# A transformer block's first projection in three fp32r passes, with its load, modulation and norm in one block

## The diff under test

The three blocks become one, `stage_first`. The modulation weights come transposed, as 96 rows of 1024 per partition, two rows to a load of 1 MB: one DVE multiply with accumulation against the broadcast condition gives 128 modulation values, with no part for TensorE. The projection splits its operands: ScalarE makes the upper parts, GpSimd the lower parts, and TensorE makes three fp32r passes over 56 chunks (8 of them 256 columns wide, the rest 512). The order of the weights changes, with the values last. Attention's first three tables are loaded into two slots of the weight ring during the last item. Dots are spread over the chunks by a table, `DOTS_AT`.

```diff
@@ class Modulation (its removed lines are in the listing above)
-    SLOTS, SUMS, BANK = 3, 3, 5
+    EARLY, QUARTERS, NEEDED = 8, 96, 16
+    def __init__(self, core, st, conds, early, later):
+        self.core, self.conds, self.early, self.later = core, conds, early, later
...
+    def place(self, n):
+        if n < self.EARLY:
+            return self.early[n], self.early_loaded[n], 16
+        n -= self.EARLY
+        return self.later[n % len(self.later)], self.later_loaded[n % len(self.later)], 16 * (n // len(self.later) + 1)
+    def load(self, sp, n):
+        to, loaded, _ = self.place(n)
+        sp.dma_start(to, self.core.dram["ada_rows"][n, :, :]).then_inc(loaded, 16)
+    def dot(self, dve, q):
+        n, f = divmod(q, 2)
+        rows, loaded, count = self.place(n)
+        if f == 0:
+            dve.wait_ge(loaded, count)
+        row = rows[:, f * D:f * D + D]
+        dve.scalar_tensor_tensor(out=row, in0=row, scalar=1.0, in1=self.conds[q // 48], op0=ALU.mult, op1=ALU.mult,
+                                 accum_out=self.core.mod[:, q:q + 1]).then_inc(self.dotted, 1)
     def finish(self, dve, lo, hi, norms):
...
+        dve.wait_ge(self.dotted, hi)
...
@@ stage_load, stage_front and stage_shifted removed; stage_first new
+def stage_first(core, zr, qk, v, h, bias, bias_loaded):
+    nc, ring, x, bank = core.nc, core.ring, core.x, core.bank
+    PLAN = [("qk", 0, 4), ("qk", 4, 4), ("z", 12, 2), ("z", 0, 4), ("z", 4, 4), ("z", 8, 4), ("v", 0, 4)]
+    ITEMS, CH, NQ = len(PLAN), 4, 8
+    CHUNKS = [(i, k) for i in range(ITEMS) for k in range(KD)]
+    SUM_AT = {17: 0, 19: 1, 21: 2, 23: 3, 24: 4, 25: 5, 27: 6, 29: 7}
+    LOG_AT = {21: 0, 23: 1, 24: 2, 25: 3, 28: 4, 29: 5, 31: 6, 33: 7}
+    EXP_AT, NORM_AT = {36: 0, 37: 2, 38: 4, 39: 6}, {40: 0, 41: 2, 42: 4, 43: 6}
+    DOTS_AT = [16 + -(-80 * c // 54) for c in range(55)] + [96, 96]
+    n_of = lambda what, i: sum(n for kind, _, n in PLAN[:i] if kind == what)
+    tile_bank = lambda i, f: bank[i % 2 * 4 + f]
+    total, sum_bank = bank[6], (bank[2], bank[3])
...
     with ExitStack() as st:
+        r_hi, r_lo = [core.sb(n, [P, KD, S], F32R, ctx=st) for n in ("rhs_hi", "rhs_lo")]
+        w_hi, w_lo = [core.sb(n, [P, CH, S], F32R, ctx=st) for n in ("w_hi", "w_lo")]
+        own = core.sb("mod_rows", [P, 2, 2 * D], ctx=st)
+        cond2 = core.sb("cond_2", [P, D], ctx=st)
...
+        flat = zr[:, :, :].rearrange("p f t -> p (f t)")
+        flat_qk, flat_v, flat_h = [of[:, :, :].rearrange("p f t -> p (f t)") for of in (qk, v, h)]
+        cond = flat[:, 0:D]
+        early = ([own[:, 0, :], own[:, 1, :]] + [flat[:, (2 * j + 1) * D:(2 * j + 3) * D] for j in range(3)]
+                 + [flat_qk[:, 2 * j * D:(2 * j + 2) * D] for j in range(2)] + [flat_v[:, 0:2 * D]])
+        later = [own[:, 0, :], own[:, 1, :], flat_h[:, 0:2 * D], flat_h[:, 2 * D:4 * D]]
+        m = Modulation(core, st, (cond, cond2[:, :]), early, later)
+        sq = zr[:, 4:4 + NQ, :]
...
         with nc.Block() as block:
             @block.sync
             def _(sp):
                 core.clear_used(sp)
+                sp.dma_start(cond, core.dram["c_rows"][0:1, :].rearrange("a n -> (a n)").partition_broadcast(P)).then_inc(c_loaded, 16)
+                m.load(sp, 0)
+                sp.dma_start(core.vec[:, :], core.dram["vec"]).then_inc(in_loaded, 16)
+                for n in range(1, 6):
+                    m.load(sp, n)
                 sp.dma_start(x[:, :, :], core.dram["xT"].rearrange("(k p) t -> p k t", p=P)).then_inc(x_loaded, 16)
+                m.load(sp, 6)
+                m.load(sp, 7)
                 ring.load(sp, 1)
+                sp.dma_start(cond2[:, :], core.dram["c_rows"][1:2, :].rearrange("a n -> (a n)").partition_broadcast(P)).then_inc(c2_loaded, 16)
+                wanted = [(1.4 * (n - 12), 0, n) for n in range(m.EARLY, m.QUARTERS // 2)] + [(8 * (i - 3) + 7, 1, i) for i in range(1, ITEMS)]
+                for _, what, n in sorted(wanted):
+                    if what == 1:
+                        ring.load(sp, n + 1)
+                        continue
+                    back = n - m.EARLY
+                    if back >= len(later):
+                        sp.wait_ge(m.dotted, 2 * (n - len(later) + 1))
+                    elif back >= 2:
+                        sp.wait_ge(r_split, KD)
+                    else:
+                        sp.wait_ge(m.dotted, 2 * (back + 1))
+                    m.load(sp, n)
+                sp.wait_ge(ring.used, 6)
+                for j, to in enumerate(bias):
+                    sp.dma_start(to, core.dram["att_bias"][j, :, :, :]).then_inc(bias_loaded[j], 16)
             @block.tensor
             def _(pe):
+                pe.wait_ge(in_loaded, 64)
                 for k in range(KD):
                     pe.wait_ge(squared, k + 1)
                     mm = pe.matmul(total[:, :], core.ones[:, :], h[:, k, :], start=k == 0, stop=k == KD - 1)
                 mm.then_inc(summed, 1)
+                for c, (i, k) in enumerate(CHUNKS):
+                    kind, _, tiles = PLAN[i]
+                    if k == 0 and i >= 2:
+                        pe.wait_ge(copied, n_of("qk", i - 1))
+                        pe.wait_ge(emptied, n_of("z", i - 1)) if i >= 4 else None
+                        if i == 4:
+                            pe.wait_ge(q_logged, NQ)
+                    if i == 0:
+                        pe.wait_ge(r_split, k + 1)
+                    pe.wait_ge(w_split, c + 1)
+                    if k == KD - 1:
+                        pe.sem_inc(ring.used, 1)
+                    for f in range(tiles):
+                        mine = slice(f * P, f * P + P)
+                        for j, (w, r) in enumerate(((w_lo, r_hi), (w_hi, r_lo), (w_hi, r_hi))):
+                            a, b = (r[:, k, mine], w[:, c % CH, :]) if kind == "v" else (w[:, c % CH, mine], r[:, k, :])
+                            mm = pe.matmul(tile_bank(i, f)[:, :], a, b, start=k == 0 and j == 0, stop=k == KD - 1 and j == 2)
+                        if c == len(CHUNKS) - 1:
+                            mm.then_inc(bank_full, 1)
+                    if c < len(CHUNKS) - 1:
+                        mm.then_inc(chunk_used, 1)
+                    if c in SUM_AT:
+                        j = SUM_AT[c]
+                        pe.wait_ge(q_squared, j + 1)
+                        if j >= 2:
+                            pe.wait_ge(q_logged, j - 1)
                         else:
+                            pe.wait_ge(copied, 4)
+                        pe.matmul(sum_bank[j % 2][:, :], core.headones[:, :], sq[:, j, :], start=True, stop=True).then_inc(q_summed, 1)
             @block.scalar
+                def row(k):
+                    act.wait_ge(scaled, k + 1)
+                    act.activation(h[:, k, :], h[:, k, :], ACT.Identity, bias=shift[:, k:k + 1]).then_inc(shifted, 1)
+                    act.wait_ge(shifted, k + 1)
+                    act.activation(r_hi[:, k, :], h[:, k, :], ACT.Copy).then_inc(r_upper, 1)
+                def upper(c):
+                    i, k = CHUNKS[c]
+                    w = ring.view(i)
+                    if k == 0:
+                        ring.arrived(act, i)
+                    if c >= CH:
+                        act.wait_ge(chunk_used, c - CH + 1)
+                    act.activation(w_hi[:, c % CH, 0:w.shape[2]], w[:, k, :], ACT.Copy).then_inc(w_upper, 1)
+                def evacuate(i):
+                    kind, at, tiles = PLAN[i]
+                    act.wait_ge(chunk_used, (i + 1) * KD)
+                    if i == 3:
+                        act.wait_ge(m.dotted, 48)
+                    if i == 4:
+                        act.wait_ge(q_normed, NQ)
+                    for f in range(tiles):
+                        if kind == "qk":
+                            act.activation(qk[:, at + f, :], tile_bank(i, f)[:, :], ACT.Copy).then_inc(copied, 1)
+                        else:
+                            act.activation(zr[:, at + f, :], tile_bank(i, f)[:, :], ACT.Copy, scale=stay[:, at + f:at + f + 1]).then_inc(stayed, 1)
+                    for j in range(at, at + 4) if kind == "qk" else ():
+                        act.wait_ge(copied, j + 1)
+                        act.activation(sq[:, j, :], qk[:, j, :], ACT.Square).then_inc(q_squared, 1)
...
+                for k in range(CH):
+                    row(k)
+                for c, (i, k) in enumerate(CHUNKS):
+                    if k == CH and i >= 1:
+                        evacuate(i - 1)
+                    if c in LOG_AT:
+                        j = LOG_AT[c]
+                        act.wait_ge(q_summed, j + 1)
+                        act.activation(sq[:, j, :], sum_bank[j % 2][:, :], ACT.Ln, scale=1.0 / HD, bias=1e-6).then_inc(q_logged, 1)
+                    for j in (EXP_AT[c], EXP_AT[c] + 1) if c in EXP_AT else ():
+                        act.wait_ge(q_logged, j + 1)
```

(182 more changed lines are left out.)

134 lines of the change are left out of this document (25 added, 109 removed).

## The computation

```python
mod = (jax.nn.silu(c.astype(jnp.float32)) @ ada_w[l].astype(jnp.float32)
       + ada_b[l].astype(jnp.float32))[:, None, :]
shift1, scale1, gate1, shift2, scale2, gate2 = jnp.split(mod, 6, axis=-1)

h = rms_norm(x, norm1_g[l]) * (1.0 + scale1) + shift1
z = (h.astype(in_dtype) @ w_in[l]).astype(jnp.float32)
qa = rms_norm(z[..., :A].reshape(B, S, ATT_HEADS, HEAD_DIM), q_norm_g[l])
ka = rms_norm(z[..., A:2 * A].reshape(B, S, ATT_HEADS, HEAD_DIM), k_norm_g[l])
va = z[..., 2 * A:3 * A].reshape(B, S, ATT_HEADS, HEAD_DIM)
att = dilated_mixture_attention(qa, ka, va).reshape(B, S, A)

zr = token_shift(z[..., 3 * A:], mu_prev[l].astype(jnp.float32), mu_next[l].astype(jnp.float32))
...
def token_shift(z, mu_prev, mu_next):
    z_prev = jnp.pad(z, ((0, 0), (1, 0), (0, 0)))[:, :-1]
    z_next = jnp.pad(z, ((0, 0), (0, 1), (0, 0)))[:, 1:]
    return z + mu_prev * (z_prev - z) + mu_next * (z_next - z)
```

## The kernel as it stood

| what | value |
|---|---|
| time, median of 3 (lowest to highest) | 2828.38 us (2825.18 to 2829.2) |
| the profiled execution: its time, its span | 2831.49 us, 2829.6 us |
| PE, DVE, ACT, POOL busy over the span | 85%, 55%, 35%, 33% |
| float32 projection matmuls of the front (records, busy) | 192, 87.2 us |
| float32 projection matmuls of the shifted part (records, busy) | 224, 100.5 us |
| DVE modulation: scaled slices, scaled-and-added slices, additions | 21.1, 97.4 and 16.6 us |
| DVE token shift, one operation of 128x511 | 0.75 us |
| PE sums of squares for queries and keys, 16 records | 7.6 us |
| data moved in the first 330 us | 74.95 MB |
| attention's first sum on DVE: idle before all 32 of them, for its tables | 12.4 us |
| one attention table, from issue to landing | 6.2 us |
| one modulation item of 2 MB, from issue to landing | 11.6 us |

### Profiler output for the unedited kernel

How to read it: one execution, slowest core, us unless ns; L and a number is a source line. 1 busy time by engine, 2 the same in 40 slices (tenths; PEclk the granted TensorE clock), 3 DMA queues, 4 the chain that set the end, 5 groups by cost and what they waited for, 6 DMA issues and landing times. The chain is left out here.

```text
span 2829.6 us, 45665 instructions
## 1 busy us (share of the span) xinstructions
PE 2400.0 (85%) x17210; PEld 1381.1 (49%) x17210; DVE 1566.6 (55%) x3598; ACT 982.0 (35%) x2562; POOL 931.7 (33%) x766
## 2 busy tenths in 40 slices
PE   6998979998899997777777777777779979889996
PEld 3544669985645443322233222332248878643333
DVE  6665555545666666666676766766554463430002
ACT  2121643333333333332333333333244332443333
POOL 0000021212243445545545555545520152223331
PEclk9999989998999999999999999999999966889998
DMA  9952100011499999999999999999942310379994
GB/s 372 365 175 92 67 16 5 4 57 67 182 395 405 379 390 407 421 421 413 421 416 412 415 419 409 418 409 418 416 185 82 119 39 2 125 285 362 375 358 168
DMA packets 174636, 770.15 MB, mean 272 GB/s; under 512 B 33728, under 2 KB 51792, under 8 KB 95056
## 3 DMA queue, kind: packets, MB, share of 16 engines
q0 software_dynamic: 87552, 545.34, 47.5%
q1 hardware_dynamic: 68176, 183.94, 17.4%
q10 hardware_dynamic: 18688, 37.95, 3.7%
HBM read 815.37 MB, written 16.78 MB: 294 GB/s over the span
## 5 line engine op out<-in xcount | busy, mean ns | idle before, releaser
L2157 PE MATMUL bank<-expert_rows,diagonals 128*128 128x512 f32 x1656 | 789.5, 615 | 203.0 <-ACT diagonals L2049 200.7
L1943 POOL DMA_INDIRECT expert_rows<-in_uv,expert_idx x414 | 531.2, 1283 | 579.1 <-PE bank L2157 478.2
L1978 DVE SCALAR_TENSOR_TENSOR expert_rows<-expert_rows,h_rows 128x1024 f32<-128x1024 f32 x414 | 507.7, 1226 | 342.8 <-DMA expert_rows<-in_uv,expert_idx 340.2
L2157 PEld LDWEIGHTS bank<-expert_rows,diagonals 128*128 128x128 f32 x1656 | 305.0, 194 | 635.3 <-ACT diagonals L2049 334.4
L2038 ACT ACTIVATE expert_act<-expert_dot 128x2 f32<-128x2 f32 x256 | 52.0, 203 | 866.3 <-DVE expert_rows L1978 656.1
L2157 PE MATMUL bank<-weight_slots,diagonals 128*128 128x512 f32 x392 | 185.6, 617 | 57.4 <-ACT diagonals L2049 57.4
L2049 ACT ACTIVATE diagonals<-ident,expert_weight 128x128 f32<-128x128 f32 x512 | 173.5, 386 | 0.0
L1978 DVE SCALAR_TENSOR_TENSOR weight_slots<-weight_slots,h_rows 128x1024 f32<-128x1024 f32 x98 | 120.1, 1225 | 90.5 <-DMA weight_slots<-in_uv,expert_idx 87.8
L1943 POOL DMA_INDIRECT weight_slots<-in_uv,expert_idx x98 | 128.0, 1306 | 115.8 <-issue 61.0
L2157 PEld LDWEIGHTS bank<-weight_slots,diagonals 128*128 128x128 f32 x392 | 72.5, 194 | 167.7 <-ACT diagonals L2049 87.0
L594 DVE TENSOR_TENSOR w_lo<-weight_slots,w_hi 128x384 fp32r<-128x384 f32 (+3 forms) x120 | 79.8, 671 | 131.4 <-ACT w_hi L545 131.2
(11 more groups left out here) (530 smaller groups left out, 3981.9 us busy)
## 6 DMA issues: line engine op xcount, KB each, us to landing
expert_w<-in_experts SPq DMA_DIRECT2D x55, 1024.0 KB, 12.1
expert_w_more<-in_experts SPq DMA_DIRECT2D x41, 1024.0 KB, 10.0
mod_w<-in_ada_w ACTq DMA_DIRECT2D x17, 2048.0 KB, 11.6
mod_w<-in_ada_w SPq DMA_DIRECT2D x7, 2048.0 KB, 16.1
weight_slots<-in_w_in SPq DMA_DIRECT2D x6, 2048.0 KB, 17.6
weight_slots<-in_w_in SPq DMA_DIRECT2D x8, 1536.0 KB, 7.4
att_bias<-in_att_bias SPq DMA_DIRECT2D x8, 1024.0 KB, 6.2
weight_slots<-in_w_out SPq DMA_DIRECT2D x4, 2048.0 KB, 10.9
```

Source lines behind the costliest of these rows:

```text
L1943: pool.indirect_dma_start(rows[j], None, core.dram["uv"], bass.IndirectOffsetOnAxis(idx[:, t, column:column + 1], 0)).then_inc(arrived[j], 16)
L1978: dve.scalar_tensor_tensor(out=u, in0=u, scalar=1.0, in1=hN[:, t, :], op0=ALU.mult, op1=ALU.mult, accum_out=dot[:, j:j + 1]).then_inc(dott ...
L2157: mm = pe.matmul(bank[2 * (t % 2) + half][:, :], diag[:, j, :], rows[slot_of(n)][:, D + half * S:D + half * S + S], start=column == 0, sto ...
```

## Measured

The kernel now needs 1.5% less time.

| | before | after |
|---|---|---|
| time, median (lowest to highest) | 2828.79 us (2825.18 to 2835.25, 4 runs) | 2787.23 us (2781.67 to 2793.97, 4 runs) |
| ratio, 95% interval | | 0.985 (0.9828 to 0.9871) |
| profiled execution, span | 2829.6 us | 2792.2 us |
| last modulation sum begins | 259.09 us | 224.11 us |
| first sum of attention on VectorE | 265.77 us | 226.17 us |

The kernel is 41.6 us faster. The profiled pair differs by 37.4 us; the output projection starts 41.9 us earlier (663.39 less 621.45), so 4.5 us are given back in later stages.

A forecast was written before the change was run, and what follows sets the result against it. VectorE was taken to bound the head, ending near 226 us; 33 us from attention starting earlier, 5 us for a table landing and 3 us for GpSimd work during waits gave 2828 - 41 = 2787 us, range 2764 to 2806.

The forecast's parts named there:

- TensorE would be held by VectorE and not set the end: In the head, TensorE alone would end near 201 us; VectorE ends later, and TensorE waits for banks VectorE empties.
- A subtraction on GpSimd costs VectorE about as much as making it there: In the head, each of 60 GpSimd subtractions costs a busy VectorE some 0.9 us, 55 us in all.
- Loads do not bound, so no wait for them in the sum: In the head, bytes stay about the same and have 185 us, so loads do not bound.
- The end of the head: VectorE ends near 40 + 131 + 55 = 226 us, so attention starts about 33 us earlier.
- One landing saved for the first table, about 5 us: At the start of attention, the first table is already there, which saves one landing, about 5 us.
- The way to a slower kernel: VectorE and GpSimd take turns, load gaps add 25 us; head ends at 273 us, time about 2837 us; slower 0.03.

## Review

### Why the prediction was right, and which terms missed

**The main cause.** The kernel got 41.6 us faster (2828.8 to 2787.2 us) because the head, which TensorE bounded, ends at 224 us where it ended at 259 us, and because attention finds its first tables in place, which brings another 7 us by the start of the output projection. Most of the head's 35 us came from taking the sums over partitions off TensorE (19.7 us of its time) and from running it with fewer gaps, not from the three passes: with everything of the change but plain float32 matmuls the head ended at 231.7 us and the kernel took 2796.9 us. Once the passes are in, VectorE, slowed by GpSimd's subtractions, holds the end at 224 us. With GpSimd writing zeros in place of subtracting the weights' lower parts, the dots (VectorE's multiplies with accumulation for the modulation) fell from a mean of 1.71 to 1.26 us, the head ended at 206.2 us and the kernel took 2769.6 us.

**TensorE would be held by VectorE and not set the end: right in kind, nearly a tie at the end.** The forecast gave TensorE alone about 201 us, and 2765 us for the kernel if GpSimd left VectorE undisturbed. The run with zeros written in place of the subtraction made that case: 206.2 us and 2769.6 us. In the changed kernel TensorE stood for 10.65 us before 188.5 us, behind ScalarE, which waited 18.16 us for VectorE. The wait was not for a bank to be emptied, as forecast: VectorE's products of queries and keys still read scratch in the tiles that ScalarE was to write. From 188.5 us TensorE ran without a gap until 223.5 us, and VectorE waited 1.2 us for its last values. So VectorE set the end by what it did up to 184 us; in the last stretch the two engines were level.

**A subtraction on GpSimd costs VectorE about as much as making it there: right in kind, too large in size.** The forecast took 0.9 us for each of 60 subtractions, 55 us, from a stretch where both engines were busy without a break. Measured, from one start to the next: the 80 dots took 131.7 us, and alone they would take 92; the norm's eight products took 9.4 and not 5.4 us, two small operations 2.4 and not 0.3 us. That is 46 us in all, or 0.77 us for each of the 60. The step that was mis-sized was to charge every subtraction to VectorE, with only 3 us given back for those that fall where VectorE waits. A held dot lost 1.1 us (2.3 after 1.21), more than 0.9, but only 42 of the 80 dots were longer than 1.25 us. The other subtractions ran beside token shifts, which keep 0.75 us as before (one of their two inputs is a PSUM bank), or while VectorE waited for a load, as four of the weights' did from 63 to 68 us. With all 56 weight subtractions moved to VectorE they added 32.9 us to its stream, the dots lost 38.9 us and the kernel took 2781.8 us.

The timelines of GpSimd and VectorE in the changed kernel show the price in steps:

```profile
76.74 1.30 POOL L560 TENSOR_TENSOR w_lo<-weight_slots,w_hi 128x512 fp32r<-128x512 f32 x1 [0.64 <-ACT w_hi L446]
...
77.43 1.69 DVE L298 SCALAR_TENSOR_TENSOR mod_rows<-mod_rows,zr 128x1024 f32<-128x1024 f32 x1 [2.48 <-DMA mod_rows<-in_ada_rows]
...
79.05 1.21 DVE L298 SCALAR_TENSOR_TENSOR mod_rows<-mod_rows,zr 128x1024 f32<-128x1024 f32 x1
...
80.20 1.21 DVE L298 SCALAR_TENSOR_TENSOR mod_rows<-mod_rows,zr 128x1024 f32<-128x1024 f32 x1
...
81.34 2.32 DVE L298 SCALAR_TENSOR_TENSOR mod_rows<-mod_rows,zr 128x1024 f32<-128x1024 f32 x1
...
91.44 1.75 DVE L298 SCALAR_TENSOR_TENSOR mod_rows<-mod_rows,zr 128x1024 f32<-128x1024 f32 x1
```

A dot takes 1.21 us alone, about 2.3 us where a subtraction of 512 columns falls on it, and 1.75 us where it is one of 256 columns (those run from 90 to 110 us). The dot at 77.43 us came in the midst of a subtraction that ended at 78.04 us (76.74 + 1.30), and itself ended 1.08 us after that, so it was held for the rest of it. A dot is thus held until the subtraction under way is over, and then runs at its own pace. This agrees with the Trainium skill, SBUF — State Buffer, section "Who interferes with whom": a VectorE instruction with two SBUF inputs contends with a GpSimd instruction that reads SBUF, not with one that only writes it, and the ports that the two engines share are an exclusive lock. By that rule the shifts and the dots beside written zeros go free, and the traces agree: 0.75 us and 1.22 us.

**Loads do not bound, so no wait for them in the sum: wrong.** The forecast had no wait for loads after the root of the norm. VectorE waited 12.4 us, 7.27 us of it for rows whose buffer, the activations' own, was free only once the activations were split at 63 us. A run with a fifth buffer for the modulation rows cut that wait to 3.76 us, but others grew (9.9 us in all, head end 225.2 us, 2789.3 us). The DMA engines moved 164 GB/s from 50 to 75 us, while loads stood for their buffers, and ran full at 401 GB/s from 75 to 125 us; that this is why a fifth buffer brought nothing is likely and not shown. The forecast had compared bytes with the whole 185 us, and not with when buffers come free.

**The end of the head: right by errors that cancel, which is luck.** Forecast 226 us, as 40 + 131 + 55; measured 224.1 us. Counted from start to start, VectorE's own work was 123 us and not 131, since the forecast summed lengths and neighbours overlap, and the lengthening was 46 us and not 55. The waits for loads were 12 us and not zero, and some 3 us went to copies of the values, the waits for them and small operations, which had no term.

**One landing saved for the first table, about 5 us: a little low.** The first sum of attention came 39.6 us earlier, 4.6 us more than the head's end. Later tables came sooner too: VectorE's waits for tables fell from 12.4 to 3.0 us, and from the head's end to the output projection 7.0 us were gained. With the tables loaded late again the kernel took 2795.7 us, 8.4 us more, or about 7 us by the ratios to the kernel before, whose intervals overlap. The forecast's 41 us were 33, 5 and 3; measured at the output projection were 35 and 7.

**The way to a slower kernel: did not come about.** The forecast's worst case needed VectorE and GpSimd to take turns over all their work and 25 us of gaps between loads. They took turns for part of the time, and VectorE's waits for loads came to 12.4 us.

### What to carry to other kernels

Before handing VectorE's elementwise work to GpSimd, look at what VectorE runs beside it. If that has two SBUF inputs, the GpSimd work can come back in full as longer VectorE instructions, as the dots here show; the token shifts, with one input in PSUM, were not lengthened. And when TensorE's matmuls get cheaper, sum up the next engine's stream at once, with its waits: here the passes were worth 8 us at the head's end, and 25 us (231.7 less 206.2) where GpSimd wrote zeros, which leaves out the contention and the weights' lower parts with it.

### What was not expected

An instruction that is held stands until the other is over, however short it is itself. Even two operations of 14 columns on VectorE, 0.17 us before, took 1.24 and 1.20 us beside GpSimd's subtractions, the second with a single tensor input; why that one was held, no run here shows. GpSimd pays as well: its subtraction of 512 columns of the weights took 1.67 us on the mean in the head and about 1.29 us where nothing ran against it.
